# Value projection of an attention layer in eight parts of 256 columns in place of four of 512

**Profiler page.** How to read it: one execution, slowest core, us unless ns; L and a number is a source line. 1 busy time by engine, 2 the same in 40 slices (tenths; PEclk the granted TensorE clock), 3 DMA queues, 4 the chain that set the end, 5 groups by cost and what they waited for, 6 DMA issues and landing times.

```text
span 1837.5 us, 24352 instructions
## 1 busy us (share of the span) xinstructions
PE 1689.5 (92%) x9130; PEld 873.0 (48%) x9130; DVE 659.4 (36%) x1397; ACT 455.8 (25%) x900; POOL 164.8 (9%) x129
## 2 busy tenths in 40 slices
PE   8998989998898779889999997899989998799996
PEld 7867643332584443333344544333348767433322
DVE  3443553221305562322222216322244445552223
ACT  1674312111204122111211101211123935111111
POOL 1013120000300100000030010000030131100000
PEclk9998989999999889999999998999999999999999
DMA  9631159999963379679983627899994420599996
GB/s 333 241 121 48 70 227 418 421 422 422 390 235 138 114 304 421 247 322 423 408 293 137 251 92 306 341 421 423 422 392 152 180 93 29 224 370 422 421 422 247
DMA packets 107163, 521.87 MB, mean 284 GB/s; under 512 B 10819, under 2 KB 19060, under 8 KB 65788
## 3 DMA queue, kind: packets, MB, share of 16 engines
q1 hardware_dynamic: 93680, 497.05, 67.5%
q10 hardware_dynamic: 11020, 14.07, 2.3%
q0 software_dynamic: 2304, 8.39, 1.2%
HBM read 510.03 MB, written 9.45 MB: 283 GB/s over the span
## 4 chain that ended last, share of the span: by engine, by line
PE 77%; DMA 9%; DVE 7%; ACT 3%; issue 2%; SPq 2%; DVEq 0%; ACTq 0%
PE bank L2141 19%; PE bank L1788 12%; PE bank L1796 11%; DMA ring<-in_e_w 9%; PE bank L2185 7%; PE bank L2218 5%; PE bank L1821 5%; PE bank L2101 3%; PE bank L1906 2%; SPq L552 2%; PE bank L2128 1%; DVE work L1631 1%; PE bank L2149 1%; PE bank L2229 1%; PE bank L2157 1%
## 5 line engine op out<-in xcount | busy, mean ns | idle before, releaser
L2141 PE MATMUL bank<-ring,work 128*64 128x512 f32 x1152 | 257.3, 594 | 11.9 <-DMA ring<-in_e_w 9.2
L1631 DVE TENSOR_TENSOR work<-bank,work 64x512 f32<-64x512 f32 x64 | 68.0, 1063 | 510.1 <-ACT work L1039 509.9
L1788 PE MATMUL bank<-HT,ring 128*128 128x256 f32 x1024 | 229.7, 384 | 0.0
L2185 PE MATMUL bank<-ring,work 128*64 128x512 f32 x896 | 207.3, 598 | 15.4 <-DMA ring<-in_e_w 7.7
L1788 PEld LDWEIGHTS bank<-HT,ring 128*128 128x128 f32 x1024 | 197.0, 193 | 36.6 <-issue 10.4
L1796 PE MATMUL bank<-ring,HT 128*128 128x512 f32 x448 | 196.4, 597 | 0.0
L2141 PEld LDWEIGHTS bank<-ring,work 128*64 128x64 f32 x1152 | 82.0, 137 | 170.3 <-issue 152.9
L1039 ACT ACTIVATE work<-bank 64x512 f32<-64x512 f32 x64 | 37.7, 589 | 426.2 <-PE bank L2141 426.2
L1796 PEld LDWEIGHTS bank<-ring,HT 128*128 128x128 f32 x448 | 84.7, 192 | 101.8 <-issue 101.8
L2218 PE MATMUL bank<-work 128*128 128x512 f32 x256 | 119.7, 611 | 5.2 <-DVE H L1654 5.2
L2185 PEld LDWEIGHTS bank<-ring,work 128*64 128x64 f32 x896 | 60.2, 136 | 127.0 <-issue 108.1
(11 more groups left out here) (321 smaller groups left out, 1786.7 us busy)
## 6 DMA issues: line engine op xcount, KB each, us to landing
ring<-in_e_w SPq DMA_DIRECT2D x144, 1024.0 KB, 16.2
ring<-in_e_w SPq DMA_DIRECT2D x56, 2048.0 KB, 18.0
early_slot<-in_e_w SPq DMA_DIRECT2D x48, 1024.0 KB, 15.5
work<-in_e_w SPq DMA_DIRECT2D x48, 1024.0 KB, 15.4
ring<-in_a_w_in SPq DMA_DIRECT2D x15, 2048.0 KB, 19.6
HT<-in_e_w SPq DMA_DIRECT2D x16, 1024.0 KB, 18.1
work<-in_e_w SPq DMA_DIRECT2D x8, 2048.0 KB, 13.7
ring<-in_c_w_in SPq DMA_DIRECT2D x8, 2048.0 KB, 25.3
```

The source lines that it names most:

```text
L1631: v.tensor_tensor(by_m(h_[j]), bank[b][CAP:, :], sil[j][CAP:, :], ALU.mult).then_inc(drained[b], 1)
L1788: ins = mm(dst[:, 0:SEQ], wt[:, k, n * P:(n + 1) * P], HT[:, k, :], start=k == 0, stop=k == KC - 1)
L2141: ins = mm(bank[b][lo:lo + CAP, :], x[:, k, :], wt[k], start=k == 0, stop=k == KC - 1, skip_group_check=True)
L2185: ins = mm(bank[b][nh * CAP:(nh + 1) * CAP, :], h[:, m, :], w2[m][:, nh * 512:(nh + 1) * 512], start=m == 0, stop=m == 3, skip_group_check ...
```

**Old kernel.**

| what | before |
|---|---|
| time, median of 3 runs | 1846.61 us (1845.67 to 1847.07) |
| span of the profiled execution, first to last instruction | 1837.5 us |
| PE busy | 1689.5 us (92%) |
| DVE busy | 659.4 us (36%) |
| ACT busy | 455.8 us (25%) |
| chain that ended last, share on PE | 77% |
| chain that ended last, share on DMA / DVE / ACT | 9% / 7% / 3% |
| mean granted TensorE clock | 0.970 |

**Computes.**

```python
q, k, v = jnp.split(x @ w_in, 3, axis=-1)
q = q.reshape(b, s, B_HEADS, 2, B_DH)
k = k.reshape(b, s, B_HEADS, 2, B_DH)
v = v.reshape(b, s, B_HEADS, 2 * B_DH)
...
logits = (einsum('bqhmd,bkhmd->bhmqk', q_blk, k) * B_DH ** -0.5 + bias)
logits = jnp.where(rel >= 0, logits, -jnp.inf)
p = jax.nn.softmax(logits, axis=-1)
attn = p[:, :, 0] - lam_full * p[:, :, 1]
return jnp.einsum('bhqk,bkhd->bqhd', attn, v)
```

**Modification.** The values are computed in eight parts of 256 columns, the columns of two heads for one tile of 128 tokens, and one part is put in front of each head. Parts 2n and 2n + 1 (both token tiles) precede heads 2n and 2n + 1. The bank plan, the release of the two weight units, ScalarE's copies and the waits of TensorE for those copies follow.

```diff
@@ plan
             for nh in range(2):
                 u = 4 + nh
-                unit(win[:, u * 512:(u + 1) * 512]..., ("v", i, TT - 1, nh))
+                unit(win[:, u * 512:(u + 1) * 512]..., ("v", i, TT - 1, 2 * nh + 1))
             for h in range(HEADS):
-                if h < 4:
-                    turns.take(4 + h % 2, "v", i, h % 2, h // 2)
+                turns.take(4 + h % 2, "v", i, h % 2, h // 2)
@@ ScalarE, attention
-                def v_in(tt, nh):
-                    emptied(a(Vb[:, tt, nh * 512:(nh + 1) * 512], wait_data(act, "v", i, tt, nh)[:, :], ACT.Copy), "v", i, tt, nh)
+                def v_in(tt, n):
+                    emptied(a(Vb[:, tt, n * SEQ:(n + 1) * SEQ], wait_data(act, "v", i, tt, n)[:, 0:SEQ], ACT.Copy), "v", i, tt, n)
-                    if h < 4:
+                    if h < HEADS:
                         v_in(h % 2, h // 2)
@@ TensorE, attention
-                def values(tt, nh, wt):
-                    done(toks(fill("v", i, tt, nh), wt, tt), "v", i, tt, nh)
+                def values(tt, n, wt):
+                    ps = fill("v", i, tt, n)
+                    cs = slice(n % 2 * SEQ, (n % 2 + 1) * SEQ)
+                    for k in range(KC):
+                        ins = mm(ps[:, 0:SEQ], HT[:, k, tt * P:(tt + 1) * P], wt[:, k, cs], start=k == 0, stop=k == KC - 1)
+                    done(ins, "v", i, tt, n)
-                    if h in (0, 2):
+                    if h in (0, 4):
                         wt = next_unit()
-                    if h < 4:
-                        values(h % 2, h // 2, wt)
+                    values(h % 2, h // 2, wt)
-                    if h in (1, 5):
+                    if h % 2:
                         for tt in range(TT):
-                            wait_copy(pe, "v", i, tt, h // 4)
+                            wait_copy(pe, "v", i, tt, h // 2)
```

More of the change, by code:

```diff
@@ L157, in plan @@
                 u = 4 + nh
-                unit(win[:, u * 512:(u + 1) * 512].rearrange("(k p) n -> p k n", p=P), ("v", i, TT - 1, nh))
+                unit(win[:, u * 512:(u + 1) * 512].rearrange("(k p) n -> p k n", p=P), ("v", i, TT - 1, 2 * nh + 1))
             for g in range(2):
```

**Estimate beforehand.** TensorE was taken to bound the head loop's first half, VectorE's softmax chain the second. Gains of 7.1 and 1.6 us less 1.3 us made 7.4 us, plus about 1 us from output projection: 1838.2 us, 8 in 10 between 1834.5 and 1841.5.

**After the run.** The kernel now needs 0.54% less time.

| what | after |
|---|---|
| time, median of 4 runs | 1835.76 us (1832.68 to 1838.26) |
| kernel before beside it, 4 runs | 1846.73 us (1845.67 to 1847.07) |
| ratio | 0.9946, 95% interval 0.993 to 0.9962 |
| profiled execution, its own time / its span | 1838.26 us / 1836.2 us |
| chain that ended last, share on PE / DMA / DVE / ACT | 78% / 9% / 7% / 3% |

A forecast was written before the change was run, and what follows sets the result against it.

The forecast's parts named there:

- The main cause: Attention head loop: half the value projection moved behind head 3 fills TensorE's idling, so TensorE bounds all eight heads.
- A part of 256 columns takes 3.46 us, and a head 5.5 us: Attention head loop: 16 pieces of 0.216 us make a 3.46 us part; with 2.07 us other TensorE work, 5.5 us.
- The 7.1 us of idling go: Second half of the head loop: TensorE's idling until VectorE has written the probabilities disappears, saving 7.1 us.
- the three waits that were named: Second half of the head loop: TensorE idles 2.23, 2.04 and 2.86 us until VectorE has written the probabilities.
- 1.3 us given back: Head loop: the first head has less cover and ScalarE's copies come in sequence in the last two, costing 1.3 us.
- 1.6 us from a higher clock at the loop's end: End of the head loop: the clock stays up, saving some 1.6 us, estimated from transposes of 0.88 instead of 0.52 us.
- About 1 us more from an output projection at a higher clock: Behind the head loop: output projection starts at a clock above 0.66, which may save about 1 us more.
- Later release of the value weights costs nothing: Value projection's weight slots come free later, but DMA engines are idle part of the time there, so nothing is charged.
- 7.4 us: Head loop: forecast gain from 7.1 us of idling and 1.6 us at the loop's end, less 1.3 us given back.
- The strongest way to the other side: Head loop: short parts fail to cover the softmax chain; eight heads take 60, not 51 us, kernel about 1856; slower 0.03.

**Why the prediction came out right, and where its sum was off.**

Forecast were 1838.2 us, 8.4 us less than the 1846.6 us of before. Measured were 1835.76 us against 1846.73 us (ratio 0.9946, 0.993 to 0.9962) and, in a second comparison, 1834.32 us against 1843.29 us (0.9945, 0.993 to 0.9959): 9 to 11 us less.

The main cause is the one forecast. In the attention loop TensorE ran out of work after head 3 and waited for VectorE's softmax chain; half of the value projection, moved there, fills most of the waiting. The loop over the heads shrank from 52.8 us to 46.7 us, and a second pair of traces has 53.3 and 46.7 us. The reason can be read in both directions: before, TensorE idled 2.23, 2.04 and 2.86 us for VectorE in heads 4 to 6; after, VectorE waits 1.42 us for TensorE in each steady head. That time in the loop is what counts was shown by putting 6.05 us of useless products into the changed kernel's loop: it took 52.7 us again, and the ratio rose from 0.9945 to 0.9981, about 6.6 us, give or take some 3 us. And it is the moving, not the mere filling: with useless products in the idle time of the kernel before, the ratio was 1.0004 (0.9988 to 1.002).

Term by term:

- **A part of 256 columns takes 3.46 us, and a head 5.5 us.** Right: 3.46 us in the chain of waits, 5.47 us from head to head. Splitting cost nothing: two parts one after the other took 7.07 us, the whole product 7.03 us. A product of 256 columns takes 2 x 0.216 us and one of 512 columns twice that, so here time goes by columns and not by the number of products. The Trainium skill, "FP8 and Floating Point Precision", section "TensorE Precision Notes", says that true float32 needs four passes through the array; no run here counts the passes, and the trace lists two records for each product.
- **The 7.1 us of idling go.** Right for the three waits that were named.
- **1.3 us given back.** Too small. The first transpose waits 1.30 us for VectorE, and heads 6 and 7 each wait 0.47 us for ScalarE to empty the value part from the bank that the transposes take next, since these heads have no logits between the two. That makes 2.24 us, 0.9 us more. So idling fell by 7.13 - 2.24 = 4.9 us.
- **1.6 us from a higher clock at the loop's end.** About right: the loop fell by 6.2 us, 1.3 us more than its idle time did, and before its last three transposes took 0.88 us, after 0.55 us.
- **About 1 us more from an output projection at a higher clock.** Wrong. The 10 us from the loop's end have a granted clock of 0.66 in both traces and the first eight transposes take 1.97 us in both. The kernel with the filled idle time shows the same: 1.00 in the 10 us that hold the end of its loop, 0.66 in the next 10 us.
- **Later release of the value weights costs nothing.** Borne out as far as the runs tell: put off in the kernel before, with all else kept, it gave a ratio of 1.0009 (0.9996 to 1.0021), which still leaves room for a cost of up to 3.9 us.

So the loop gave 6.2 to 6.6 us where 7.4 us were forecast, the output projection nothing where about 1 us was, and the whole 8.4 us was passed only because of some 3 us that the forecast had no term for. To that extent it is luck that the time came so near the forecast; by the loop alone it would have been about 1840.3 us (an estimate, 1846.7 us less 6.4 us), which lies inside the stated range.

The 3 us were measured in both other kernels whose value projection is in parts of 256 columns: the kernel before with each product merely split had a ratio of 0.9984 (0.9969 to 0.9999, so only just clear of 1), with a loop of 53.3 us as before; the changed kernel with its loop brought back to 52.7 us kept 0.9981 (0.9972 to 0.9991). They come neither from the loop, nor from the release of the weights, nor from a busier TensorE; nor does the clock give them, for its mean over the timed runs was 0.967 in the kernel with split products and in the kernel before beside it. Where they lie stays open: span less loop was 1784.7 to 1789.5 us in eight profiled executions, no less with parts of 256 columns than without, and one kernel differed from itself by up to 4.7 us. The one hint is a wait: TensorE waited for expert weights in front of the experts' last product 7.1 to 8.8 us in the four profiles without such parts and 4.7 to 5.8 us in the four with them, in part already in layer 0, ahead of the changed stage. Why it shrank, and whether it gives the 3 us, no run shows. That the code's other length or place matters is a guess that no run tested; the kernel with useless products in its idle time is longer too and gained nothing.

The strongest way to the other side, value parts too short to cover the softmax chain, did not occur: 1.42 us of slack were left in each steady head. It does show at the rim, at head 0, where only one short part and two sets of logits had run.

**What to carry to other kernels.**

Where one loop has a stretch bound by one engine and a stretch bound by another, compare the time from iteration to iteration in each: here 8.94 and 4.09 us, with movable work of 6.87 us. Spread evenly over all iterations, the movable work should leave each one just above the chain of the other engine (5.47 us against 4.09 us), and cutting it must cost nothing: here two parts took 7.07 us where one product took 7.03 us. The Trainium skill, "Perfetto Trace Analysis", section "Optimization Strategy", gives the general form, that where the most-contended engine changes over time "performance may be improved by interleaving those regimes"; the traces here agree, with 6.2 us of 52.8 us.

Two profiled spans that differ by 1.3 us say nothing against a gain of 10 us when one kernel's executions are 4.5 us apart: compare the stage that changed, and leave the total to repeated runs.

**What the runs showed of the hardware.**

The granted clock falls even where TensorE is never idle for long: in the loop before, with no gap over 2.9 us, in its second profile it averaged 0.75 over the 10 us that hold the waits of heads 5 and 6, so that part of the stretch ran at 1.2 GHz and part at 2.4 GHz. Filling the gaps moves the fall to the first long wait behind the loop (6.02 us for the norm of the heads; 1.00 in the 10 us that hold the end of the loop, 0.66 in the next 10 us) but doesn't spare it.

The falls come in other stages from one execution to the next. One lies in the experts of the attention layer, in code that the change does not touch. The same stretch of the program, first in the first profile of before, then in that of the changed kernel (the third number from the end is the granted clock):

```profile
684.00:741.00 57.00, 51.25 (x307) 21.27 (x306) 19.20 (x34) 11.52 (x20) 0.00 (x0) 1.00 0.94 389
```

```profile
676.00:737.00 61.00, 55.27 (x303) 21.89 (x302) 19.25 (x34) 11.51 (x20) 0.00 (x0) 0.92 0.90 372
```

It takes about 57 us at a clock of 1.00 and 61 us at 0.92. In the second profile of the kernel before it took about 59 us at 0.94, and in the second profile of the changed kernel again 61 us at 0.92. One such place can be nearly as large as the 4 to 5 us by which executions of one kernel differ outside the loop.
